# Expert matmuls in column tiles of 64 and 32 instead of 32 alone, with the hidden layer turned on TensorE

## The chip, the cores and the metric

One core of a Trainium2 chip runs the kernel. The metric is the device time of one execution in microseconds (us), the median of three runs. TensorE multiplies, VectorE (DVE), ScalarE (ACT) and GpSimd (POOL) do the rest, and SyncE (SP) issues the weight loads. SBUF holds the tiles, PSUM (the tile `PS`, 8 banks of 512 float32 columns in each of 128 partitions) takes what TensorE writes.

## The reference

The input is 256 tokens of 1024 float32 values. A first block of two layers runs (attention with three branches and a convolution, then a dense feed-forward layer in the first layer and a mixture of experts in the second), and a second block of two layers follows. The change touches the mixture of experts alone:

```python
def moe_swiglu(h, router, wg, wu, wd):            # 8 experts, each token goes to 2
    logits = (xt @ router).astype(jnp.float32)
    top_logit, top_e = lax.top_k(logits, TOP_K)
    gate = jax.nn.softmax(top_logit, axis=-1)
    ...                                           # tokens are grouped by expert, in blocks
    ys = lax.map(expert_block, (xs, blk_e))       # (silu(x @ wg[e]) * (x @ wu[e])) @ wd[e]
    ys = ys * slot_gate[:, None]
    out = jax.ops.segment_sum(ys, slot_tok, num_segments=n_tok + 1)[:n_tok]
```

`wg[e]` and `wu[e]` are 1024 x 3584, `wd[e]` is 3584 x 1024, all float32: 44 MB an expert, 352 MB in all.

## The kernel before

The kernel is written without a scheduler. Each engine has its own instruction stream, in the order of the code, and streams meet at semaphores. A stage of the model is a function (`moe(st)`) in the stream of each engine, and `Signal` objects such as `s_h` count through the stages.

**Weights.** All weights pass through `ring`, four slots of 2 MB. SyncE issues the loads in a fixed order and waits, before each, until the slot four places back has been used (`Ring.room`).

**Experts.** Every expert gets 96 token slots (`CAP`); a matmul with a 0/1 matrix gathers the tokens into `XEH` (the tile GS for experts 0 to 3, KZ for 4 to 7), transposed: 128 channels in the partitions, 96 slots in the columns, 8 blocks of channels. An overflow path takes more than 96 tokens an expert; it does not run with these inputs. The hidden width 3584 is walked in two rounds an expert, of 4 x 512 and 4 x 384 hidden units (`ROUNDS`, W = 512 or 384), so there are 16 rounds.

**One round on TensorE.** `wide("mg")` computes x @ wg into banks 0 to 2, then comes `down` of the round before, then `wide("mu")` computes x @ wu into banks 3 to 5. In `wide`, the stationary operand is 32 token slots (32 columns of the array), the moving one is W columns of weights. Four such matmuls go to the four 32-column strips of the array (output partitions 32j to 32j+31), each with another quarter j of the weights. The index t walks the three groups of 32 slots, c the 8 channel blocks, q the 4 ring slots. So PSUM holds hidden values as 32 tokens x 4 quarters in the partitions, and the quarters' columns are taken with a step (`(m j i)`) so that 32x32 block transposes give the operand that `down` needs.

**Between.** ScalarE takes the sigmoid of banks 0 to 2 into `HG` (tile QT, L1006), VectorE multiplies it by the gate (L1720) and by the up part (L1732), and turns `HG` into `HM` (tile R) by three 32x32 block transposes (`turned_h`, L1706), signal `s_htv`.

**Down.** `down(n)` multiplies `HM`, 32 token columns at a time, by the `wd` rows in the ring, 256 columns in each of the four strips, and adds over both rounds of an expert in banks 6 and 7. Each of the 28 blocks of 128 hidden units an expert takes 12 matmuls.

**Out.** ScalarE copies the sums to `YC` (`save_y`, L993). Twelve small DMAs, six issued by GpSimd (L725) and six by ScalarE (L999), lay the tokens into the partitions of `YS` (`rows_of`). `scatter` multiplies by the weighted 0/1 matrix `PT` into banks 3 and 4, and VectorE adds it to `X` (L1713). The scatter of an expert stands inside the next expert's first `down`.

All matmuls are issued through the helper `mm` on L1956; a float32 matmul appears as two instructions in the trace, a transpose as one.

Of the kernel before, what the change touches and what calls it, by code (L numbers as in the profile page):

```python
# [16 lines left out]
P = 128  # L17
# [5 lines left out]
NE = 8  # L23
# [107 lines left out]
def build(nc, A, out):  # L131
    with ExitStack() as ctx:
# [199 lines left out]
        s_h = signal("s_h", ffn1=14, moe=16, ffn2=11)  # L332
        s_dn = signal("s_dn", ffn1=12, ffn2=9)
# [93 lines left out]
        s_md = signal("s_md", moe=64)  # L427
        s_htv = signal("s_htv", moe=16)
        s_yc = signal("s_yc", moe=8)
        s_ys, s_ysa = signal("s_ys", moe=96 * NE), signal("s_ysa", moe=96 * NE)  # L430
# [110 lines left out]
        def rows_of(h, t):  # L541

            return YS[32 * t:32 * t + 32, 256 * h:256 * h + 256], YC[32 * h:32 * h + 32, 256 * t:256 * t + 256]

# [10 lines left out]
        def _(e):  # L555
# [13 lines left out]
            def ffn(st, F, wg, wu, wd):  # L569
# [6 lines left out]
                for j in range(F // 256):  # L576
                    if j + 1 < F // 256:
                        gu(j + 1)
                    if st == 4 and j == 0:
                        e.wait_ge(*s_ys(3, 96 * NE))  # L580
                        e.wait_ge(*s_ysa(3, 96 * NE))
# [16 lines left out]
            def moe(st):  # L598
# [7 lines left out]
                def down(n):  # L606
                    ex, f, W = ROUNDS[n]
                    for j in range(4):
                        src = A["moe_w_down"][0, ex][f + W * j:f + W * j + W, :].rearrange("(c p) n -> p c n", p=P)
# [41 lines left out]
        def _(e):  # L651
# [65 lines left out]
            def moe(st):  # L717

                for ex in range(NE):
# [3 lines left out]
                    for h in range(2):  # L723
                        for t in range(3):
                            e.dma_start(*rows_of(h, t)).then_inc(s_ys.sem, 16)  # L725
# [10 lines left out]
        def _(e):  # L736
# [238 lines left out]
            def moe(st):  # L975
# [11 lines left out]

                def save_y(ex):
                    e.wait_ge(*s_md(st, 8 * ex + 8))
                    if ex:  # L990
                        e.wait_ge(*s_ys(st, 96 * ex))
                        e.wait_ge(*s_ysa(st, 96 * ex))
                    e.activation(YC, PS[:, 6:8, :].rearrange("p h n -> p (h n)")[:, 0:768], ACT.Copy).then_inc(s_yc.sem, 1)  # L993
                    e.wait_ge(*s_yc(st, ex + 1))
                    if ex:
                        e.wait_ge(*s_sct(st, 2 * ex))
                    for h in (2, 3):
                        for t in range(3):
                            e.dma_start(*rows_of(h, t)).then_inc(s_ysa.sem, 16)  # L999

                gathered(0)
                for n, (ex, f, W) in enumerate(ROUNDS):
                    e.wait_ge(*s_mg(st, 4 * n + 4))
                    if n:
                        e.wait_ge(*s_htv(st, n))
# [7 lines left out]
                    if n and n % 2 == 0:  # L1013
                        save_y(ex - 1)
                save_y(7)
# [141 lines left out]
        def _(e):  # L1157
# [485 lines left out]
            def moe(st):  # L1643
# [57 lines left out]
                def turned_h(n):  # L1701

                    W = ROUNDS[n][2]
                    e.wait_ge(*s_h(st, n + 1))
                    for t in range(3):
                        w = e.transpose(HM[:, t, 0:W], HG[:, t, 0:W])  # L1706
                    w.then_inc(s_htv.sem, 1)
# [9 lines left out]
                for n, (ex, f, W) in enumerate(ROUNDS):  # L1717
                    h = HG[:, :, 0:W]
# [14 lines left out]
                    turned_h(n)  # L1733
# [992 lines left out]
```

## Time and profile before

| | us |
|---|---|
| median of three runs (2888.79 to 2889.78) | 2888.96 |
| the profiled execution's own time | 2888.96 |
| its span | 2887.1 |
| TensorE matmuls busy | 2789.7 (97%) |
| VectorE busy | 1265.7 (44%) |
| ScalarE busy | 412.7 (14%) |

The span runs from the first to the last instruction in the trace. "Busy" is the time in which at least one instruction of an engine runs. TensorE's matmuls overlap and their ends are modelled, so the difference between two starts says more than a duration. The mixture of experts is the stretch from about 689 to 1583 us. In the rows, `128*32 128x256` is a matmul with 128 rows by 32 columns of stationary operand and 128 x 256 of moving operand, and `PS<-ring,R` says that it writes PS and reads ring and R. "<-issue" is time in which an engine waited for nothing that the profile shows. A letter q behind an engine means its instruction queue.

### The profile page before, as it was taken

What the parts mean: (1) busy time and instruction counts of PE and PEld (TensorE: products, weight loads), DVE (VectorE), ACT (ScalarE), POOL (GpSimd) and SP (SyncE); (2) the same over time, 40 slices, a digit from 0 to 9 for tenths busy, and PEclk for the clock granted to TensorE, in tenths of its full rate; (3) what the DMA queues carried; (4) which work ended last, traced back from release to release, by engine and by line L of the source; (5) the groups of instructions that cost most, each with busy time, mean ns of one, the idle gap of its engine ahead of it and who ended that gap; (6) DMA issues with size and microseconds to landing.
All of it is one profiled execution on the core that took longest, in us unless ns stands there. A gap on an engine that the chain in (4) does not pass through costs nothing.

```text
span 2887.1 us, 50068 instructions
## 1 busy us (share of the span) xinstructions
PE 2789.7 (97%) x22470; PEld 1799.2 (62%) x22470; DVE 1265.7 (44%) x2292; ACT 412.7 (14%) x1055; POOL 153.2 (5%) x221
## 2 busy tenths in 40 slices
PE   6899999889999999999998999999999999999998
PEld 5567787544543443444434887586877887587876
DVE  4847775841011110110101676163776776163544
ACT  3530003530000000000000100241101100241001
POOL 5300003300000000000000000000000000000000
PEclk9899999989999999999999999999999999999999
DMA  6337774416999999999999775424874874514452
GB/s 206 117 117 263 265 246 150 144 59 236 407 387 403 395 406 383 390 405 390 393 403 328 237 261 180 168 81 151 272 264 150 288 263 160 189 64 155 154 168 81
DMA packets 288880, 705.56 MB, mean 244 GB/s; under 512 B 10055, under 2 KB 134744, under 8 KB 272277
## 3 DMA queue, kind: packets, MB, share of 16 engines
q1 hardware_dynamic: 245552, 622.39, 58.8%
q10 hardware_dynamic: 40340, 77.18, 7.7%
q8 instruction: 178, 2.92, 0.4%
q0 software_dynamic: 2768, 2.73, 0.4%
q14 instruction: 42, 0.34, 0.0%
HBM read 698.07 MB, written 1.05 MB: 242 GB/s over the span
## 4 chain that ended last, share of the span: by engine, by line
PE 92%; DVE 4%; DMA 3%; ACT 1%; issue 1%; ACTq 0%; DVEq 0%; SPq 0%
PE PS L1956 90%; DMA ring<-in_moe_w_up_dram 2%; DMA ring<-in_w_in_dram 1%; PE PS L1992 1%; DVE SM L1582 0%; PE PS L2602 0%; DVE PS L1580 0%; PE PS L2239 0%; DVE R L1603 0%; DVE SM L1165 0%; ACT R L940 0%; ACT R L757 0%; PE PS L2528 0%; ACTq L999 0%; DVE SM L1193 0%
## 5 line engine op out<-in xcount | busy, mean ns | idle before, releaser
L1956 PE MATMUL PS<-ring,R 128*32 128x256 f32 (+1 forms) x6304 | 703.8, 411 | 3.1 <-DVE R L1706 3.1
L1956 PEld LDWEIGHTS PS<-ring,R 128*32 128x32 f32 (+1 forms) x6304 | 349.6, 122 | 322.9 <-issue 213.4
L1956 PEld LDWEIGHTS PS<-XT,ring 128*128 128x128 f32 x2720 | 365.1, 192 | 55.8 <-issue 33.0
L1956 PE MATMUL PS<-XT,ring 128*128 128x128 f32 (+1 forms) x2720 | 392.0, 303 | 7.2 <-DMA ring<-in_w_in_dram 2.8
L1956 PE MATMUL PS<-ring,GS 128*32 128x512 f32 (+2 forms) x3200 | 294.5, 529 | 1.9 <-DMA ring<-in_moe_w_up_dram 1.1
L1956 PE MATMUL PS<-ring,KZ 128*32 128x384 f32 (+1 forms) x3072 | 291.2, 539 | 1.4 <-DMA ring<-in_moe_w_up_dram 1.3
L1956 PEld LDWEIGHTS PS<-ring,GS 128*32 128x32 f32 x3200 | 108.7, 110 | 183.7 <-issue 177.0
L1956 PEld LDWEIGHTS PS<-ring,KZ 128*32 128x32 f32 x3072 | 99.2, 110 | 189.1 <-issue 179.6
L1956 PE MATMUL PS<-R,ring 128*128 128x128 f32 x1856 | 216.7, 275 | 0.0
L1732 DVE TENSOR_TENSOR QT<-QT,PS 128x1536 f32<-128x1536 f32 (+1 forms) x16 | 24.9, 1554 | 426.9 <-PE PS L1956 426.9
L1956 PEld LDWEIGHTS PS<-R,ring 128*128 128x128 f32 x1856 | 211.9, 192 | 0.0
L1956 PE MATMUL PS<-ring,XT 128*128 128x512 f32 (+2 forms) x512 | 195.0, 541 | 0.0
L1956 PEld LDWEIGHTS PS<-ring,XT 128*128 128x128 f32 x512 | 97.0, 190 | 95.3 <-issue 89.9
L1720 DVE TENSOR_TENSOR QT<-QT,PS 128x1536 f32<-128x1536 f32 (+1 forms) x16 | 24.9, 1554 | 258.6 <-ACT QT L1006 258.6
L1307 DVE TENSOR_TENSOR QT<-QT,PS 128x256 f32<-128x256 f32 x147 | 61.3, 420 | 174.9 <-PE PS L1956 172.3
L1006 ACT ACTIVATE QT<-PS 128x1536 f32<-128x1536 f32 (+1 forms) x16 | 20.7, 1292 | 723.2 <-PE PS L1956 723.2
L1956 PE MATMUL PS<-R,M 128*128 128x128 f32 (+1 forms) x1024 | 121.1, 279 | 1.0 <-DVE R L1300 1.0
L1956 PEld LDWEIGHTS PS<-R,M 128*128 128x128 f32 (+1 forms) x1024 | 114.8, 190 | 3.9 <-issue 2.8
L1307 DVE TENSOR_TENSOR M<-QT,PS 128x256 f32<-128x256 f32 x205 | 80.5, 416 | 68.7 <-PE PS L1956 40.8
L845 ACT ACTIVATE KZ<-M 128x512 f32<-128x512 f32 x58 | 36.5, 629 | 511.9 <-DVE M L1307 511.9
L1956 PE MATMUL PS<-R,MT 128*128 128x128 f32 x864 | 100.9, 275 | 0.0
L1956 PEld LDWEIGHTS PS<-R,MT 128*128 128x128 f32 x864 | 98.6, 192 | 0.0
(343 smaller groups left out, 2601.7 us busy)
## 6 DMA issues: line engine op xcount, KB each, us to landing
ring<-in_moe_w_gate_dram SPq DMA_DIRECT2D x32, 2048.0 KB, 11.0
ring<-in_moe_w_up_dram SPq DMA_DIRECT2D x32, 2048.0 KB, 11.6
ring<-in_moe_w_down_dram SPq DMA_DIRECT2D x32, 2048.0 KB, 12.8
ring<-in_moe_w_gate_dram SPq DMA_DIRECT2D x32, 1536.0 KB, 11.0
ring<-in_moe_w_up_dram SPq DMA_DIRECT2D x32, 1536.0 KB, 9.6
ring<-in_moe_w_down_dram SPq DMA_DIRECT2D x32, 1536.0 KB, 10.0
ring<-in_ffn_wg_dram SPq DMA_DIRECT2D x44, 1024.0 KB, 5.4
ring<-in_ffn_wu_dram SPq DMA_DIRECT2D x44, 1024.0 KB, 8.0
```

Of the source, the lines that this page charges most:

```text
L845: e.activation(SIG, CQ[:, 0, :, :].rearrange("p q n -> p (q n)"), ACT.Sigmoid).then_inc(s_sig.sem, 1)
L1006: e.activation(HG[:, :, 0:W], PS[:, 0:3, 0:W], ACT.Sigmoid).then_inc(s_sig.sem, 1)
L1307: e.tensor_tensor(out, x, y, ADD).then_inc(s_cq.sem, 1)
L1720: e.tensor_tensor(h, h, PS[:, 0:3, 0:W], MUL).then_inc(s_silu.sem, 1)
L1732: e.tensor_tensor(h, h, PS[:, 3:6, 0:W], MUL).then_inc(s_h.sem, 1)
L1956: return e.matmul(o, lhsT, rhs, start=first, stop=last)
L1992: w = e.transpose(turn_bank(st, b, c), XS[b][:, c * P:c * P + P], ident)
```

## The change

The 96 token slots are no longer taken as three groups of 32, but as 64 and 32. In `wide`, slots 0 to 63 are a stationary operand of 64 columns; two matmuls go to the two halves of the array, for quarters j and j+2, so banks 0 and 1 (3 and 4) hold two quarters each, and bank 2 (5) holds the 32 others as before. In `down`, slots 0 to 63 take two matmuls of 512 columns instead of eight of 256. Within each ring slot the 64-column matmuls and the 32-column ones are issued together, in alternating order (`few`). The quarters' columns are contiguous now.

VectorE's block transposes go. TensorE turns `HG` by 128x128 transposes (`turn_h`) into banks 3 to 5, after half of the next round's gate phase (`mid`), and ScalarE (parts 0 and 2) and VectorE (part 1) copy them to `HM`. The `wd` rows are loaded with W/128 neighbouring rows in each partition. The twelve small DMAs become six, all issued by GpSimd. New signals `s_ht` and `s_hta` carry this, `s_ysa` goes.

```diff
@@ -606,7 +603,7 @@
                 def down(n):
                     ex, f, W = ROUNDS[n]
                     for j in range(4):
-                        src = A["moe_w_down"][0, ex][f + W * j:f + W * j + W, :].rearrange("(c p) n -> p c n", p=P)
+                        src = A["moe_w_down"][0, ex][f + W * j:f + W * j + W, :].rearrange("(p c) n -> p c n", c=W // P)
                         load(("md", n, j), (src, W // P, D, 0))
 
                 for n in range(16):
...
@@ -721,8 +718,10 @@
                     if ex:
                         e.wait_ge(*s_sct(st, 2 * ex))
                     for h in range(2):
-                        for t in range(3):
-                            e.dma_start(*rows_of(h, t)).then_inc(s_ys.sem, 16)
+                        e.dma_start(YS[0:64, 512 * h:512 * h + 512], YC[64 * h:64 * h + 64, 0:512]).then_inc(s_ys.sem, 16)
+                    for h in range(4):
+                        e.dma_start(YS[64:96, 256 * h:256 * h + 256],
+                                    YC[32 * h:32 * h + 32, 512:768]).then_inc(s_ys.sem, 16)
 
             setup()
             mix1(0, 0)
...
@@ -985,24 +984,25 @@
                         e.activation(XEH[hf][:, :, c, :], PS[:, B, 0:4 * CAP].rearrange("p (e n) -> p e n", e=4),
                                      ACT.Copy, scale=vcol("ffn_norm_g", 1, c)).then_inc(s_xea.sem, 1)
 
+                def turned_h(n):
+                    W = ROUNDS[n][2]
+                    for r in (0, 2):
+                        e.wait_ge(*s_ht(st, 3 * n + r + 1))
+                        e.activation(HM[:, r, 0:W], PS[:, 3 + r, 0:W], ACT.Copy).then_inc(s_hta.sem, 1)
                 def save_y(ex):
                     e.wait_ge(*s_md(st, 8 * ex + 8))
                     if ex:
                         e.wait_ge(*s_ys(st, 96 * ex))
-                        e.wait_ge(*s_ysa(st, 96 * ex))
                     e.activation(YC, PS[:, 6:8, :].rearrange("p h n -> p (h n)")[:, 0:768], ACT.Copy).then_inc(s_yc.sem, 1)
-                    e.wait_ge(*s_yc(st, ex + 1))
-                    if ex:
-                        e.wait_ge(*s_sct(st, 2 * ex))
-                    for h in (2, 3):
-                        for t in range(3):
-                            e.dma_start(*rows_of(h, t)).then_inc(s_ysa.sem, 16)
 
                 gathered(0)
                 for n, (ex, f, W) in enumerate(ROUNDS):
+                    if n:
+                        turned_h(n - 1)
                     e.wait_ge(*s_mg(st, 4 * n + 4))
                     if n:
-                        e.wait_ge(*s_htv(st, n))
+                        e.wait_ge(*s_ht(st, 3 * n))
                     e.activation(HG[:, :, 0:W], PS[:, 0:3, 0:W], ACT.Sigmoid).then_inc(s_sig.sem, 1)
                     if n == 0:
                         gathered(1)
...
@@ -1699,12 +1700,9 @@
                                         vcol("ffn_norm_g", 1, c), None, MUL).then_inc(s_xev.sem, 1)
 
                 def turned_h(n):
                     W = ROUNDS[n][2]
-                    e.wait_ge(*s_h(st, n + 1))
-                    for t in range(3):
-                        w = e.transpose(HM[:, t, 0:W], HG[:, t, 0:W])
-                    w.then_inc(s_htv.sem, 1)
+                    e.wait_ge(*s_ht(st, 3 * n + 2))
+                    e.tensor_copy(HM[:, 1, 0:W], PS[:, 4, 0:W]).then_inc(s_htv.sem, 1)
 
                 def scatter(ex, b):
                     e.wait_ge(*s_sct(st, 2 * ex + b + 1))
...
@@ -1715,6 +1713,8 @@
 
                 gathered(0)
                 for n, (ex, f, W) in enumerate(ROUNDS):
+                    if n:
+                        turned_h(n - 1)
                     h = HG[:, :, 0:W]
                     e.wait_ge(*s_sig(st, n + 1))
                     e.tensor_tensor(h, h, PS[:, 0:3, 0:W], MUL).then_inc(s_silu.sem, 1)
...
@@ -1730,7 +1730,7 @@
                     e.wait_ge(*s_silu(st, n + 1))
                     e.wait_ge(*s_mu(st, 4 * n + 4))
                     e.tensor_tensor(h, h, PS[:, 3:6, 0:W], MUL).then_inc(s_h.sem, 1)
-                    turned_h(n)
+                turned_h(15)
                 ahead(st + 1)
                 n = e.value_load(MOSTI[0:1, 0:1], min_val=0, max_val=S)
                 with e.If(n > CAP):
...
@@ -2369,29 +2369,50 @@
                 def expert_x(ex, c, lo, hi):
                     return XEH[ex // 4][:, ex % 4, c, lo:hi]
 
-                def wide(kind, n, bank, sig):
+                def wide(kind, n, bank, sig, mid=None):
 
 
                     ex, f, W = ROUNDS[n]
                     for q in range(4):
                         key = (kind, n, q)
-                        wt = rg.view(key, 2, 4 * W).rearrange("p c (m j i) -> p c j m i", j=4, i=32)
+                        wt = rg.view(key, 2, 4 * W)
                         e.wait_ge(*rg.landed[key])
                         if kind == "mg" and n in (0, 8):
                             e.wait_ge(*s_xea(st, n // 2 + q + 1))
                             e.wait_ge(*s_xev(st, n // 2 + q + 1))
-                        for c in (2 * q, 2 * q + 1):
-                            for t in range(3):
-                                for j in range(4):
-                                    w = mm(PS[32 * j:32 * j + 32, bank + t, 0:W], expert_x(ex, c, 32 * t, 32 * t + 32),
-                                           wt[:, c % 2, j, :, :], c == 0, c == 7)
+                        for few in (q % 2, 1 - q % 2):
+                            for c in (2 * q, 2 * q + 1):
+                                if few:
+                                    for j in range(4):
+                                        w = mm(PS[32 * j:32 * j + 32, bank + 2, 0:W], expert_x(ex, c, 64, 96),
+                                               wt[:, c % 2, j * W:j * W + W], c == 0, c == 7)
+                                    continue
+                                for k in range(2):
+                                    for J in range(2):
+                                        j = 2 * J + k
+                                        w = mm(PS[64 * J:64 * J + 64, bank + k, 0:W], expert_x(ex, c, 0, 64),
+                                               wt[:, c % 2, j * W:j * W + W], c == 0, c == 7)
                         w.then_inc(sig.sem, 1)
+                        if q == 1 and mid:
+                            mid()
+                def turn_h(n):
+                    nb = ROUNDS[n][2] // P
+                    e.wait_ge(*s_h(st, n + 1))
+                    for r in range(3):
+                        h = HG[:, r, 0:nb * P].rearrange("p (m c) -> p c m", c=nb)
+                        for c in range(nb):
+                            w = e.transpose(PS[:, 3 + r, c * P:c * P + P], h[:, c, :], ident)
+                        w.then_inc(s_ht.sem, 1)
 
                 def down(n):
                     ex, f, W = ROUNDS[n]
                     nb = W // P
                     first, last = n % 2 == 0, n % 2 == 1
+                    e.wait_ge(*s_hta(st, 2 * n + 2))
                     e.wait_ge(*s_htv(st, n + 1))
                     if first and ex:
                         e.wait_ge(*s_yc(st, ex))
...
@@ -2399,14 +2420,19 @@
                         key = ("md", n, j)
                         wt = rg.view(key, nb, D)
                         e.wait_ge(*rg.landed[key])
-                        for c in range(nb):
-                            on, off = first and j == 0 and c == 0, last and j == 3 and c == nb - 1
-                            at = (nb * j + c) * 32
-                            for t in range(3):
-                                for h in range(4):
-                                    w = mm(PS[32 * h:32 * h + 32, 6 + t // 2, t % 2 * 256:t % 2 * 256 + 256],
-                                           HM[:, t, at:at + 32], wt[:, c, 256 * h:256 * h + 256], on and t != 1, off and t != 0)
+                        for few in (j % 2, 1 - j % 2):
+                            for c in range(nb):
+                                on, off = first and j == 0 and c == 0, last and j == 3 and c == nb - 1
+                                if few:
+                                    at = c * P + 32 * j
+                                    for h in range(4):
+                                        w = mm(PS[32 * h:32 * h + 32, 7, 0:256], HM[:, 2, at:at + 32],
+                                               wt[:, c, 256 * h:256 * h + 256], on, off)
+                                    continue
+                                at = c * P + 64 * (j // 2)
+                                for h in range(2):
+                                    w = mm(PS[64 * h:64 * h + 64, 6, :], HM[:, j % 2, at:at + 64],
+                                           wt[:, c, 512 * h:512 * h + 512], on, off)
                         w.then_inc(s_md.sem, 1)
                         if first and ex and j in (0, 2):
                             scatter(ex - 1, j // 2)
...
@@ -2431,7 +2456,7 @@
                     else:
                         e.wait_ge(*s_xea(st, 2))
                         e.wait_ge(*s_xev(st, 1))
-                    wide("mg", n, 0, s_mg)
+                    wide("mg", n, 0, s_mg, (lambda: turn_h(n - 1)) if n else None)
                     if n == 0:
                         gather(1)
                         turn_p()
...
@@ -2442,6 +2467,7 @@
                         if n % 2 and n >= 3:
                             e.wait_ge(*s_xm(st, n - 1))
                     wide("mu", n, 3, s_mu)
+                turn_h(15)
                 down(15)
                 e.wait_ge(*s_most(st, 1))
                 n = e.value_load(MOSTI[0:1, 0:1], min_val=0, max_val=S)
```

TensorE's order before, from the first gate phase with a `down` behind it (round 1) to the next up phase; GS holds the tokens, R the turned hidden values:

```order
L1956 MATMUL PS<-ring,GS 32x384 x96
L1956 MATMUL PS<-ring,R 32x256 x192
L1956 MATMUL PS<-ring,GS 32x384 x96
L1956 MATMUL PS<-ring,GS 32x512 x96
L1956 MATMUL PS<-ring,R 32x256 x144
L1956 MATMUL PS<-ring,GS 32x512 x96
```

The same place of the changed kernel, as far as the first `down` (L2408 is the new transpose, C the identity, QT the tile of `HG`):

```order
L1956 MATMUL PS<-ring,GS 64x384 x8
L1956 MATMUL PS<-ring,GS 32x384 x16
L1956 MATMUL PS<-ring,GS 64x384 x8
L2408 MATMUL PS<-C,QT 128x128 x12
L1956 MATMUL PS<-ring,GS 64x384 x8
L1956 MATMUL PS<-ring,GS 32x384 x16
L1956 MATMUL PS<-ring,GS 64x384 x8
L1956 MATMUL PS<-ring,R 64x512 x8
L1956 MATMUL PS<-ring,R 32x256 x32
L1956 MATMUL PS<-ring,R 64x512 x16
L1956 MATMUL PS<-ring,R 32x256 x32
L1956 MATMUL PS<-ring,R 64x512 x8
```

Each phase of one kind of tile has become five pieces, with four changes between 64 and 32 columns, and the transposes stand in the middle of the gate phase. VectorE's order before, in rounds 0 and 1:

```order
L1732 TENSOR_TENSOR QT<-QT,PS 128x1536
L1706 STREAM_TRANSPOSE R<-QT 128x512 x3
L1720 TENSOR_TENSOR QT<-QT,PS 128x3x384
L1732 TENSOR_TENSOR QT<-QT,PS 128x3x384
L1706 STREAM_TRANSPOSE R<-QT 128x384 x3
```

And now:

```order
L1732 TENSOR_TENSOR QT<-QT,PS 128x1536
L1705 COPY R<-PS 128x512
L1720 TENSOR_TENSOR QT<-QT,PS 128x3x384
L1732 TENSOR_TENSOR QT<-QT,PS 128x3x384
L1705 COPY R<-PS 128x384
```

Three transposes on VectorE have become one copy, which now waits for TensorE.

## Rows read from the trace of the kernel before

**Rows 1.** The page: GB/s in the 40 slices; one DMA queue (packets, MB, share).
```profile
GB/s 206 117 117 263 265 246 150 144 59 236 407 387 403 395 406 383 390 405 390 393 403 328 237 261 180 168 81 151 272 264 150 288 263 160 189 64 155 154 168 81
...
q8 instruction: 178, 2.92, 0.4%
```

**Rows 2.** Windows of the stage: engines' busy us (x); TensorE clock, DMA share, GB/s.
```profile
1100.00:1200.00 100.00, 98.74 (x1280) 42.23 (x1276) 12.05 (x12) 3.40 (x3) 2.94 (x6) 1.00 0.99 395
...
sum 850.00, PE 847.56 PEld 371.37 DVE 89.38 ACT 24.90 POOL 20.73; mean PE 94.17 PEld 41.26 DVE 9.93 ACT 2.77 POOL 2.30
```

**Rows 3.** Waits of 700 to 1600 us: waiter <- waited for: us, times, longest.
```profile
ACT QT L1006 <- PE PS L1956: 701.7, 15, 59.8
...
PE PS L1956 <- DMA ring<-in_moe_w_up_dram: 2.3, 2, 1.3
...
SPq L564 <- PE PS L1956: 792.9, 184, 6.8
```

**Rows 4.** TensorE in order of time in a `down` with scatters: start, duration, what.
```profile
1173.78 5.36 PE L1956 MATMUL PS<-ring,R 128*32 128x256 f32 x96
1179.07 1.98 PE L1956 MATMUL PS<-R,XT 96*128 96x512 f32 x4
1180.98 10.57 PE L1956 MATMUL PS<-ring,R 128*32 128x256 f32 x192
1191.48 1.98 PE L1956 MATMUL PS<-R,XT 96*128 96x512 f32 x4
1193.39 5.39 PE L1956 MATMUL PS<-ring,R 128*32 128x256 f32 x96
1198.60 21.67 PE L1956 MATMUL PS<-ring,KZ 128*32 128x384 f32 x248
```

**Rows 5.** Lines by form, TensorE, 700 to 1600: xcount | busy us, mean ns.
```profile
L1956 PE MATMUL PS<-ring,R 128*32 128x256 f32 x5376 | 296.0, 379 | 3.1 <-DVE R L1706 3.1
L1956 PE MATMUL PS<-ring,KZ 128*32 128x512 f32 x1536 | 167.1, 592 | 1.4 <-DMA ring<-in_moe_w_up_dram 1.3
```

**Rows 6.** TensorE in order of time, in the second mix.
```profile
1938.73 1.09 PE L2602 MATMUL PS<-C,R 128*128 128x128 f32 x8
1939.76 1.08 PE L1956 MATMUL PS<-R 128*64 128x256 f32 x8
1940.77 3.72 PE L1956 MATMUL PS<-XT,ring 128*128 128x256 f32 x16
1944.33 1.04 PE L2602 MATMUL PS<-C,R 128*128 128x128 f32 x8
1945.30 1.08 PE L1956 MATMUL PS<-R 128*64 128x256 f32 x8
```

**Rows 7.** Lines by form, other engines, 700 to 1600.
```profile
L1706 DVE STREAM_TRANSPOSE R<-QT 128x512 f32<-128x512 f32 x24 | 15.2, 683 | 0.3
...
L805 ACT ACTIVATE GB<-PS 128x512 f32<-128x512 f32 x2 | 1.2, 600 | 0.8 <-PE PS L1956 0.8
```

**Rows 8.** The chain that ended last, one piece: start, us, what.
```profile
1944.49 0.87 PE PS L2602 x8
```

**Rows 9.** Lines by form, TensorE, whole span: one line of transposes.
```profile
L2239 PE MATMUL PS<-C,R 128*128 128x128 f32 x96 | 17.8, 335 | 14.6 <-ACT R L952 14.6
```

**Rows 10.** Order of time at the end of the stage, weight loads left out.
```profile
1552.73 1.35 DVE L1732 TENSOR_TENSOR QT<-QT,PS 128x1152 f32<-128x1152 f32 x1 [19.68 <-PE PS L1956]
...
1555.67 15.75 PE L1956 MATMUL PS<-ring,R 128*32 128x256 f32 x288 [3.08 <-DVE R L1706]
...
1572.32 4.61 ACTq L999 DMA_DIRECT2D R<-R  x6
1572.58 2.94 POOL L725 DMA_DIRECT2D R<-R  x6 [92.66 <-ACT R L993]
...
1579.16 5.46 PE L1956 MATMUL PS<-R,XT 96*128 96x512 f32 x6 [7.75 <-DMA R<-R]
```

**Rows 11.** Window of the second mix that holds 24 transposes.
```profile
1932.00:1946.00 14.00, 14.00 (x91) 11.09 (x88) 10.27 (x26) 7.33 (x22) 0.00 (x0) 1.00 0.00 1
```

More of the change, by code:

```diff
@@ L332, in build @@
         s_h = signal("s_h", ffn1=14, moe=16, ffn2=11)
+        s_ht = signal("s_ht", moe=48)
         s_dn = signal("s_dn", ffn1=12, ffn2=9)
@@ L427, in build @@
         s_md = signal("s_md", moe=64)
+        s_hta = signal("s_hta", moe=32)
         s_htv = signal("s_htv", moe=16)
         s_yc = signal("s_yc", moe=8)
-        s_ys, s_ysa = signal("s_ys", moe=96 * NE), signal("s_ysa", moe=96 * NE)
+        s_ys = signal("s_ys", moe=96 * NE)
         s_sct = signal("s_sct", moe=18)
@@ L539, in shift_of @@
             return MODC[:, l, 24 * k + c:24 * k + c + 1]
-        def rows_of(h, t):
-            return YS[32 * t:32 * t + 32, 256 * h:256 * h + 256], YC[32 * h:32 * h + 32, 256 * t:256 * t + 256]
         def score_bank(i):
@@ L580, in ffn @@
                         e.wait_ge(*s_ys(3, 96 * NE))
-                        e.wait_ge(*s_ysa(3, 96 * NE))
                     load(("dn", st, j), (wd[256 * j:256 * j + 256, :].rearrange("(c p) n -> p c n", p=P), 2, D, 0))
@@ L1732, in moe @@
                     e.tensor_tensor(h, h, PS[:, 3:6, 0:W], MUL).then_inc(s_h.sem, 1)
-                    turned_h(n)
+                turned_h(15)
                 ahead(st + 1)
@@ L2416, in scatter @@
                         e.wait_ge(*s_ys(st, 96 * ex + 96))
-                        e.wait_ge(*s_ysa(st, 96 * ex + 96))
                     elif ex < 7:
```

## The prediction

> **What bounds the kernel now.** I read the slices first, then the windows, the waits, and last the order in time inside the stage that the diff touches. That stage, the mixture of experts, is slices 11 to 21 and parts of their neighbours. There the DMA engines move 383 to 407 GB/s, far more than anywhere else [rows 1], and in the stretch from 1100 to 1200 us they have a share of 0.99 beside a TensorE that is busy for 98.74 of 100 us [rows 2]. So two things could bound the stage, and the argument turns on which.
>
> The windows from 700 to 1550 us show 847.56 us of busy TensorE in 850, which leaves 2.44 us of idle, and the granted clock of the stretch shown is 1.00 [rows 2]. The waits say the same from the other side: TensorE stood still for DMA in this stage for 2.3 us, while the queue that issues the weight loads stood waiting for TensorE to free a ring slot for 792.9 us [rows 3]. ScalarE waits for TensorE for 701.7 us in 15 places. TensorE is the bound, the loads are close behind it, and the other engines are far off.
>
> The end of a matmul is modelled, so "busy" could hide stalls; the starts exclude it. Each float32 matmul is two instructions, and one instruction from each of the four column tiles runs at the same time, as one group. The 48 groups of the `down` step between two scatters take 1180.98 to 1191.48, 0.219 us each with everything; the 24 groups before and after take 5.29 and 5.21 [rows 4]. Two passes of 256 columns at 2.4 GHz, the level of a granted 1.00, are 0.213. I use 0.216 for such a group. The array streams, with nothing to take out but 3 ns a group. Groups of 512 columns in `wide` average 0.435 (four times 167.1/1536) [rows 5], against 0.427 of streaming.
>
> **What the change does to the streaming.** Nothing. Of 96 token slots, 64 now go through two tiles of 64 columns and 32 through four tiles of 32. Per block of `wide` there were 3 x 2 groups of four; now there are 2 x 2 groups of two and 1 x 2 of four, each as long as before. That two tiles of 64 do run side by side is in the trace: in the second mix, 8 instructions of 128*64 with 256 columns go from 1939.76 to 1940.77, four pairs in 1.01 us [rows 6]; one after the other they would need 1.73. In `down`, 6 groups of 256 columns a block become 2 of 512 and 2 of 256: the same columns in two groups fewer. At 3 ns a group and 224 blocks that is 1.3 us; the averages, 0.220 (four times 296.0/5376) and 0.435 [rows 5], would give 2.4, but hold the drains below too. I take **-1.2**.
>
> **Mode changes in the array: +27.8.** Each of the 16 rounds has three phases (gate, `down`, up), and the new loops change between 64 and 32 columns four times in each: 192 changes, 96 each way, which the order shows as well. Before there were none. The trace prices them by the scatter, which is not tiled. Leaving 32: 24 groups take 5.29, less 24 x 0.216 = 5.18, so 0.11 us. Entering 32: 5.21 less 5.18, so 0.03 [rows 4]. Entering and leaving the whole array: four scatter matmul instructions take 1.91, less 4 x 0.429 = 1.72, so 0.19 to 0.20 [rows 4]. Entering and leaving 64: 1.01 less 4 x 0.216 = 0.86, so 0.15 [rows 6]. These fit a drain of 0.10 to 0.11 on leaving, plus the exposed weight load on entering, which grows with the columns: 0.03, 0.05, 0.10. So 32 to 64 costs 0.11 + 0.05 = 0.16, 64 to 32 costs 0.10 + 0.03 = 0.13, and 96 x 0.29 = 27.8 us. No row shows a direct change between 64 and 32. Bounds: nothing if it is free, and 192 x 0.20 = 38 if each cost what the untiled pair costs. I take the nearest rows, since all four kinds of change there pay.
>
> The trace thus has a drain at each change of column tiling. The Trainium skill, page "TensorEngine Tiling (Array Packing)", section "Key Properties", states it as a rule: "Mode switching requires drain". By that rule the change pays at every one of the 192 places; were only a change to the untiled array to drain, the rival below would hold.
>
> **Transposes on TensorE: +18.3, and +4.7 for their places.** VectorE's three block transposes a round go (x24 of 0.683 us in the rounds of 512 [rows 7], and as many of 384). They lay on an engine that waits, under the gate phase, and their going gives back nothing but once at the end. In their place TensorE turns 128x128 blocks, 3 x 4 or 3 x 3 a round, 21 an expert, 168 in all, in the middle of the gate phase, where it had no gap. Each is one instruction. Eight of them on L2602 stand in the chain at 0.87 us, 0.109 each [rows 8], so 168 x 0.109 = 18.3. The stationary side is HG read with a step of 3 or 4 elements, which no row shows. The floor is 0.109; the ceiling is L2239's mean of 17.8/96 = 0.185 [rows 9], 31 in all, 13 more. I take 0.109, from the transposes that stand in a row without waits, as these will. Each turn stands between 64-column groups: leave 64 (0.10), first transpose (0.06: 1938.73 to 1939.76 is 1.03 where 8 x 0.109 and a drain of 0.10 make 0.97, which is 1944.33 to 1945.30 [rows 6]), leave the whole array (0.10), enter 64 (0.05). That is 0.31, and 15 x 0.31 = 4.7; the sixteenth stands in the tail.
>
> **Waits that the change adds.** The turn waits for the product on VectorE (1.35 us in a round of 384 [rows 10], about a third more in one of 512), which ends under the first half of the gate phase, some 8 to 10 us long: hidden. The three copies out of PSUM (ScalarE 0.600 for 128x512, VectorE about the same [rows 7]) lie under the second half, and `down` then waits for them no longer. ScalarE's sigmoid and VectorE's silu are queued behind these copies; ScalarE alone waits 701.7 us for TensorE [rows 3]. Cost 0. Without that cover each round would pay some 2 us, 30 in all.
>
> **The tail.** Before the last `down`: product, VectorE's transposes, then the start at 1555.67, that is 1.59 after the product's end at 1554.08 [rows 10]. Now nine transposes (0.98), a first-weights delay and drain of some 0.25, and a copy of about 0.5, so **+0.2**. After it: ScalarE issues six DMAs until 1576.93 and POOL six until 1575.52; TensorE resumes at 1579.16 [rows 10]. Now POOL alone issues six, larger ones. If the landing follows the last issue as before, it comes 1.4 earlier: **-1.4** (0 if the bigger pieces eat it up).
>
> **Waits that go.** With TensorE slower by 5% of the stage, the loads gain slack, and the 2.4 us of idle go: **-2.4**. The new layout of the `down` weights gives each partition one run of 12 or 16 KB in place of rows of 4 KB. It can only matter if the loads bind.
>
> **The sum**: 27.8 + 18.3 + 4.7 + 0.2 - 2.4 - 1.2 - 1.4 = +46.0, on the profiled execution's own 2888.96 (span 2887.1 and 1.9 around it), which is also the median of the three runs: **2935 us**.
>
> **The rivals.**
> Free changes between 32 and 64. The 32-column tiles might empty one by one while the 64s load behind them. For it: no row has this pair. Against it: four other changes pay 0.10 or more. Price: -27.8, so 2907.
>
> Transposes dearer. The strided read, or the clock falling around them. Against it: the stretch from 1932 to 1946 us with 24 transposes has a granted clock of 1.00 [rows 11]. Price: +13 at 0.185 each, up to +18 at twice the price: 2948 to 2953.
> The Trainium skill, page "TensorE: Matmul & The Clock Gate", section "Part 4: PE-mode transpose", says that transposes do not keep the array at its full clock; the 1.00 of that stretch speaks against it.
>
> Loads turn bad. The queue whose packets are 16 KB (178 packets, 2.92 MB, 0.4% of 16 engines' span) moves 16 GB/s an engine, the weight loads in the stage 25 (395/16) [rows 1, 2]. If the `down` weights, a third of 352 MB, moved at 16 x 16 = 253 GB/s, they would take 464 us in place of 293, and the loads of the stage 1051 us against the 894 that the stage takes now (689 to 1583): near 3046. Against it: q8 carries instructions to elsewhere.
>
> Not slower. The loads, at a share of 0.99, set the pace, and what is added falls into waits of TensorE. It decides from the point where TensorE's true idle reaches the 51 us that are added. For it: the DMA share. Against it: 2.44 us of idle, and groups at 0.216 where streaming alone is 0.213. Time 2888.96 - 1.4 = 2887.6.
>
> **How the numbers follow.** Forecast 0.71, with its own range 2925 to 2943. Free changes 0.13 (2907), dearer transposes 0.09 (2950), bad loads 0.02 (3046), not slower 0.05 (2888). The range 2905 to 2953 takes in the first three. About 0.2% (5.8 us) is what a measurement of this kernel can tell from no change: slower 0.95, same 0.03, faster 0.02.
>
> **What would show it.** In the new profile the gate and up phases should hold gaps of 0.13 and 0.16 us between groups of 64 and 32 (start to start beyond streaming), twelve a round. The PE transposes should be x168 at 0.11 between starts. TensorE should wait for DMA nowhere in the stage, the DMA share should fall to about 0.94, and the stage should be longer by 46 us with nothing changed before 640 and after it. The forecast fails if the gaps at 32/64 are under 0.05, if transposes stand 0.2 apart, or if TensorE waits for ring slots.

## The result: slower by 1.7%

The changed kernel takes 2939.18 us in the median of four runs (2936.85 to 2940.97), the kernel before 2889.37 on the same chip. The ratio is 1.0169, with a 95% interval of 1.0151 to 1.0186, that is +49.8 us where +46.0 was forecast. The profiled execution took 2940.23 us. Its page begins so; the last row is GB/s in the 40 slices:

```profile
span 2938.3 us, 40877 instructions
...
PE 2841.6 (97%) x17902; PEld 1752.6 (60%) x17902; DVE 1248.9 (43%) x2260; ACT 430.1 (15%) x1087; POOL 153.6 (5%) x221
...
GB/s 203 115 115 267 277 230 159 115 58 297 377 365 384 367 386 355 368 392 357 372 380 353 233 260 217 163 117 115 243 273 184 249 269 186 159 85 154 155 163 81
```

TensorE issues 4568 instructions fewer (17902, and 22470 before) and is busy 52 us longer. In slices 11 to 21, inside the stage, the DMA engines moved between 383 and 407 GB/s before [rows 1] and move between 355 and 392 now. The windows, with the columns of [rows 2], the sum now over 700 to 1600:

```profile
1100.00:1200.00 100.00, 99.05 (x735) 35.80 (x731) 7.33 (x6) 4.44 (x6) 2.98 (x6) 1.00 0.94 371
...
sum 900.00, PE 897.50 PEld 327.41 DVE 73.17 ACT 41.32 POOL 21.06; mean PE 99.72 PEld 36.38 DVE 8.13 ACT 4.59 POOL 2.34
```

The share of the DMA engines in the same stretch went from 0.99 to 0.94, and TensorE's clock stays granted in full. The stage as a whole is best taken between two matmuls that both kernels have: the first gather of tokens (M,R) and the first scatter of the last expert (R,XT behind the DMAs). TensorE's order of time, first the kernel before, then the changed one:

```profile
642.94 12.07 PE L1956 MATMUL PS<-M,R 128*128 128x384 f32 x32 [0.47 <-DVE M L1677]
...
1579.16 6.39 PE L1956 MATMUL PS<-R,XT 96*128 96x512 f32 x8 [7.75 <-DMA R<-R]
```

```profile
642.88 12.09 PE L1956 MATMUL PS<-M,R 128*128 128x384 f32 x32 [0.47 <-DVE M L1678]
...
1629.40 6.85 PE L1956 MATMUL PS<-R,XT 96*128 96x512 f32 x8 [7.34 <-DMA R<-R]
```

That is 936.22 and 986.52 us, so 50.3 of the difference in span (51.2) lie inside the stage. The remaining 0.9 lies behind it. The code there is the same. A stretch at half the clock (granted 0.50 from 1625.6 to 1635.8) follows the wait of the tail, and it falls a little differently in every trace: the scatter takes 6.39 us before and 6.85 now.

**Where it went.** TensorE's order of time over one and a half rounds; a row lumps 64- and 32-column matmuls of one name together:

```profile
1135.56 1.30 PE L2408 MATMUL PS<-C,QT 128*128 128x128 f32 x9
1136.79 10.81 PE L1956 MATMUL PS<-ring,KZ 128*64 128x512 f32 x64
1147.43 16.23 PE L1956 MATMUL PS<-ring,R 128*64 128x512 f32 x144
1163.48 10.76 PE L1956 MATMUL PS<-ring,KZ 128*64 128x512 f32 x64
1175.19 18.84 PE L1956 MATMUL PS<-ring,KZ 128*64 128x512 f32 x128 [0.95 <-DMA ring<-in_moe_w_up_dram]
1193.96 1.73 PE L2408 MATMUL PS<-C,QT 128*128 128x128 f32 x12
1195.62 8.25 PE L1956 MATMUL PS<-ring,KZ 128*64 128x384 f32 x64
```

A turn is the transposes of one round. That of 9 takes 1.23 us until the next group starts, that of 12 takes 1.66. The `down` of a round of 384 takes from 1147.43 to 1163.48, 16.05 us: 24 groups of 512 columns and 24 of 256 are 24 x (0.429 + 0.216) = 15.48, which leaves 0.57 for four changes of tiling. The weight loads of TensorE (PEld) show the single change; each steady group loads the weights of the next one while it runs:

```profile
1149.15 0.14 PEld L1956 LDWEIGHTS PS<-ring,R 128*64 128x64 f32 x2 [0.29 <-issue]
1150.10 2.32 PEld L1956 LDWEIGHTS PS<-ring,R 128*32 128x32 f32 x48 [0.81 <-issue]
...
1152.83 0.20 PEld L1956 LDWEIGHTS PS<-ring,R 128*64 128x64 f32 x4 [0.41 <-issue]
1153.31 0.14 PEld L1956 LDWEIGHTS PS<-ring,R 128*64 128x64 f32 x2 [0.29 <-issue]
```

The load at 1149.15 is the last one for a pair of 64s. That pair starts one group later, at 1149.58, and ends its streaming at 1150.01. The first load for the 32s comes at 1150.10: it was not drawn ahead, it waited for the drain, 0.1 us. The twelve groups of 32s then take until 1152.83, 2.73 in place of 12 x 0.216 = 2.59, which is 0.03 for the first load and 0.11 for the drain behind. Entering the 64s costs 0.05: the next load is at 1153.31, 0.48 later where 0.43 is steady. Over the whole stage the starts give, beyond the time of the columns alone (0.427 us for a group of 512): 64 to 32, 0.102 + 0.027 us; 32 to 64, 0.116 + 0.053. With 96 of each that is 28.6 us. Each of the four numbers still holds the 2.5 ns that a steady group pays as well; without them the changes cost **27.7 us**.

The waits from 700 to 1640 us, for TensorE and for the queue of the weight loads (waited for: us, times, longest):

```profile
PE PS L1956 <- DMA ring<-in_moe_w_up_dram: 2.5, 2, 1.5
...
SPq L562 <- PE PS L1956: 849.1, 185, 7.3
```

They answer to [rows 3], in a stage that is 50 us longer: the queue waits 849.1 us for room where it waited 792.9, yet TensorE's own waits for the loads have not gone. The tail, in order of time:

```profile
1602.50 1.35 DVE L1732 TENSOR_TENSOR QT<-QT,PS 128x1152 f32<-128x1152 f32 x1 [20.36 <-PE PS L1956]
...
1603.91 1.30 PE L2408 MATMUL PS<-C,QT 128*128 128x128 f32 x9 [1.53 <-DVE QT L1732]
...
1605.79 16.28 PE L1956 MATMUL PS<-ring,R 128*64 128x512 f32 x144 [0.58 <-ACT R L991]
...
1623.22 1.03 POOL L721 DMA_DIRECT2D R<-R  x2 [97.17 <-ACT R L997]
1624.24 1.96 POOL L723 DMA_DIRECT2D R<-R  x4
```

From the end of the product (1603.85) to `down` it takes 1.94 us, where it took 1.59 [rows 10]. The wait for the last DMAs is 7.34 where it was 7.75. The last of them is issued by 1626.20, and TensorE resumes at 1629.40, 3.20 us later; before, it resumed 2.23 us after the last issue (1576.93 and 1579.16 [rows 10]).

### The profile page after: what moved, and what is told of

It is laid out like the page before. It is cut to its first block, busy times and chain, and to the rows that moved or that the text cites. A ratio compares the mean times of both kernels' runs of the same rounds, so it can differ in the third digit from the quotient of the medians.

```text
span 2938.3 us, 40877 instructions
## 1 busy us (share of the span) xinstructions
PE 2841.6 (97%) x17902; PEld 1752.6 (60%) x17902; DVE 1248.9 (43%) x2260; ACT 430.1 (15%) x1087; POOL 153.6 (5%) x221
## 4 chain that ended last, share of the span: by engine, by line
PE 92%; DVE 4%; DMA 2%; ACT 1%; issue 1%; POOL 0%; DVEq 0%; SPq 0%; ACTq 0%
PE PS L1956 90%; DMA ring<-in_moe_w_up_dram 1%; DMA ring<-in_w_in_dram 1%; PE PS L2408 1%; PE PS L1992 1%; DVE SM L1583 0%; PE PS L2628 0%; DVE PS L1581 0%; PE PS L2239 0%; DVE R L1604 0%; DVE SM L1166 0%; ACT R L939 0%; ACT R L756 0%; PE PS L2554 0%; DMA R<-R 0%
## 5 line engine op out<-in xcount | busy, mean ns | idle before, releaser
L1956 PE MATMUL PS<-ring,R 128*32 128x256 f32 (+2 forms) x3616 | 711.7, 489 | 0.6 <-ACT R L991 0.6
L1956 PEld LDWEIGHTS PS<-ring,R 128*32 128x32 f32 (+2 forms) x3616 | 286.9, 137 | 383.9 <-issue 352.6
L1956 PE MATMUL PS<-ring,GS 128*64 128x384 f32 (+4 forms) x2176 | 305.4, 527 | 2.4 <-DMA ring<-in_moe_w_up_dram 1.5
L1956 PE MATMUL PS<-ring,KZ 128*64 128x512 f32 (+3 forms) x2048 | 301.4, 543 | 1.0 <-DMA ring<-in_moe_w_up_dram 1.0
L1956 PEld LDWEIGHTS PS<-ring,GS 128*32 128x32 f32 (+1 forms) x2176 | 103.2, 122 | 199.2 <-issue 191.7
L1956 PEld LDWEIGHTS PS<-ring,KZ 128*64 128x64 f32 (+1 forms) x2048 | 99.7, 123 | 196.8 <-issue 191.4
L991 ACT ACTIVATE R<-PS 128x512 f32<-128x512 f32 (+1 forms) x32 | 17.4, 544 | 639.9 <-PE PS L2408 639.9
```

What stands on the lines that cost most here:

```text
L991: e.activation(HM[:, r, 0:W], PS[:, 3 + r, 0:W], ACT.Copy).then_inc(s_hta.sem, 1)
L1956: return e.matmul(o, lhsT, rhs, start=first, stop=last)
```

## The experiments

Eight kernels ran, in other sessions than the result. The kernel before was slower there (2894.08 and 2892.88 in the median, between 2888 and 2897), so times are given with their ratio to it, and the fine comparison is made by the traces, with the same two marks as above. Two things move these marks without belonging to the experiments: the first gather takes 12.0 us or, where more of it falls into a stretch at half the clock, up to 13.4 (granted clock from 643 to 655 us: 0.88 in the changed kernel, 0.84 and 0.82 where it takes 12.7 and 13.4); and in two kernels such a stretch falls into the last `down`.

**Transposes on TensorE alone.** The kernel before, all tiles 32 columns wide and with its twelve small DMAs; the edit in short:

```diff
 # TensorE, wide: as before, but contiguous quarters, and the turn after two ring slots
-  wt[:, c % 2, j, :, :], c == 0, c == 7)
+  wt[:, c % 2, j * W:j * W + W], c == 0, c == 7)
   w.then_inc(sig.sem, 1)
+  if q == 1 and mid:
+      mid()                                  # turn_h(n - 1) of the changed kernel
 # TensorE, down
-  at = (nb * j + c) * 32
+  at = c * P + 32 * j
 # copies of the turned parts, signals and layout of the down weights as in the change
```

> The kernel before with 32-column tiles everywhere and its twelve small DMAs, but with the hidden layer turned on TensorE in the middle of the gate phase and the new layout of the down weights. Theory A (every change between column tilings drains, transposes cost their own time): no 64-column tiles, so only the turns are paid. From the trace of the changed kernel a turn of 12 is 1.66 us and one of 9 is 1.23 us from the first transpose to the next group; with leaving 32 (0.12) and entering 32 (0.03) that is 8 x 1.80 + 7 x 1.37 = 24.0, the last one in the tail +0.4: 24.4 us above before, 2914. Rival B (the changes between 64 and 32 are cheap, and what costs is the turn, the copies or the new loads): nearly the whole loss of 50 us, 2930 or more.

Measured: 2922.35 us, ratio 1.0102 (1.0086 to 1.0119). Its marks and its wait for loads:

```profile
644.67 12.08 PE L1966 MATMUL PS<-M,R 128*128 128x384 f32 x32 [0.47 <-DVE M L1688]
...
1609.64 5.68 PE L1966 MATMUL PS<-R,XT 96*128 96x512 f32 x8 [9.25 <-DMA R<-R]
```

```profile
PE PS L1966 <- DMA ring<-in_moe_w_up_dram: 4.2, 6, 1.3
```

964.97 us, 28.75 above before. Of these, 1.9 are more waits for the loads (4.2 against 2.3 in [rows 3]) and 1.5 a longer wait for the last DMAs (9.25 against 7.75). The 25.3 left are near theory A's 24.4. The 24.4 left the longer waits out: as a whole, the median is 28.3 above that of before on the same chip. Rival B wanted 41 or more and falls: the turn is about half of the loss.

**Tiles alone.** The changed kernel without transposes, so that `HM` is a plain copy of `HG`:

```diff
 # ScalarE, parts 0 and 2 (VectorE part 1 in the same way)
-  e.wait_ge(*s_ht(st, 3 * n + r + 1))
-  e.activation(HM[:, r, 0:W], PS[:, 3 + r, 0:W], ACT.Copy)
+  e.wait_ge(*s_h(st, n + 1))
+  e.activation(HM[:, r, 0:W], HG[:, r, 0:W], ACT.Copy)
 # TensorE
-  wide("mg", n, 0, s_mg, (lambda: turn_h(n - 1)) if n else None)
+  wide("mg", n, 0, s_mg)
```

> The changed kernel without any transposes: HM is a plain copy of HG (ScalarE two parts, VectorE one), so the hidden layer is not turned and the expert outputs are not those of the reference; all matmuls have the same shapes and tiles. Theory A: 192 changes between 64 and 32 columns cost 96 x 0.129 + 96 x 0.169 = 28.6, less 1.2 for 448 groups fewer and some 0.8 in the tail: 26.6 above before, 2916. Rival B: within 5 us of before, 2890 to 2894.

Measured: 2917.48 us, ratio 1.0085 (1.0068 to 1.0102), 24.6 us.

```profile
642.34 12.77 PE L1956 MATMUL PS<-M,R 128*128 128x384 f32 x32 [0.47 <-DVE M L1678]
...
1607.47 6.29 PE L1956 MATMUL PS<-R,XT 96*128 96x512 f32 x8 [7.38 <-DMA R<-R]
```

965.13 us, 28.9 above before, where 26.6 was expected. Three things are on top: 0.7 in the first gather (12.77 where it took 12.07), 0.8 more waits for loads (3.1 us), and some 1.6 from a halved clock at the start of the last `down`, behind a wait of 2.5 us for the copies. Its window (busy us, granted clock, DMA share, GB/s):

```profile
1582.00:1585.00 3.00, 2.76 (x8) 0.51 0.94 360
```

Without them 25.8 are left. Rival B, within 5 us of before, is out. The two halves together are 57.6; less their own extra waits and clock (1.9 + 1.5 + 0.7 + 0.8 + 1.6) they are 51.1, against 50.3 for the change. By the medians on one chip they are 28.3 + 23.4 = 51.7, against 49.8. The loss is the sum of two costs, and to within 1 or 2 us they do not interact.

**Nearly twice the changes of tiling** (355 in place of 192):

```diff
-  for few in (q % 2, 1 - q % 2):             # wide; in down: (j % 2, 1 - j % 2)
+  for few in (0, 1):                         # in both
```

> The changed kernel with the order 64 then 32 in every ring slot instead of alternating, the same matmuls otherwise. 64 to 32 happens 192 times instead of 96; 32 to 64 192 times, less 14 that fall on a scatter and 15 on a turn, 163 instead of 96. Theory A: 96 x 0.129 + 67 x 0.169 + 0.6 for dearer turns and scatters = 24.3 more than the changed kernel, 2963. Rival B (a change is hidden, or the drain is paid once per phase): the changed kernel's time, 2939.

Measured: 2960.47 us, ratio 1.0232 (1.0215 to 1.0249).

```profile
641.52 13.46 PE L1956 MATMUL PS<-M,R 128*128 128x384 f32 x32 [0.88 <-DVE M L1678]
...
1652.55 6.22 PE L1956 MATMUL PS<-R,XT 96*128 96x512 f32 x8 [7.45 <-DMA R<-R]
```

1011.03 us, 24.5 above the changed kernel, with the same matmuls in another order; 24.3 was expected. That the two agree so closely is luck. The first gather took 13.46 us where it took 12.09, and the last `down` ran into a stretch at half the clock, which the changed kernel has not (columns as above):

```profile
1627.00:1630.00 3.00, 3.00 (x10) 0.50 0.79 315
```

Without these (1.4 and 1.7 us), and with 1.0 for waits for loads that this kernel did not have (1.5 against 2.5), 22.4 are left. The medians differ by 21.3, the ratios by 18; the profiled execution, 2963.70, was the slowest of its four. So about nine tenths of the expected price is paid by the trace and the medians, and three quarters by the ratios. The price is paid at each change, and a rival in which it is hidden or paid once a phase falls.

**Half the changes**, in short:

```diff
+  part(0, 0); part(1, 0)                     # 64 columns, ring slots 0 and 1
+  if mid: mid()
+  part(0, 1); part(1, 1)                     # 32 columns, both signal their slot
+  part(2, 1); part(3, 1)                     # 32 columns, slots 2 and 3
+  part(2, 0); part(3, 0)                     # 64 columns, both signal their slot
```

> The changed kernel with two ring slots taken together: 64-column matmuls of slots 0 and 1, then all 32-column ones, then the 64-column ones of slots 2 and 3, so two changes a phase instead of four, and the turn stands at one of them. Theory A: 48 x 0.298 + 15 x 0.155 = 16.6 less than the changed kernel, 2922.5, if the loads keep up (slot 3 is needed 3.5 us earlier and slot 0 comes free 3.5 us later in each phase). Rival B: the changed kernel's time. Rival C (the loads are so close behind that they bind as soon as slots come free later): fewer gaps between tiles, but waits of TensorE for the ring instead, and a time at or above 2935.

Measured: 2993.06 us, ratio 1.0343 (1.0322 to 1.0365): the slowest of all. Rival C holds. TensorE's waits for loads:

```profile
PE PS L1956 <- DMA ring<-in_moe_w_up_dram: 33.9, 22, 3.4
...
PE PS L1956 <- DMA ring<-in_moe_w_gate_dram: 9.7, 10, 1.3
...
PE PS L1956 <- DMA ring<-in_moe_w_down_dram: 6.3, 7, 1.9
```

They were 2.5 us and are 49.9, in 39 places. The windows (busy us, granted clock, DMA share, GB/s) lose both idle time and, in some of them, clock:

```profile
800.00:900.00 100.00, 94.43 (x662) 0.98 0.90 354
900.00:1000.00 100.00, 92.66 (x690) 0.97 0.88 345
```

One of the longer waits and what follows:

```profile
947.86 15.80 PE L1956 MATMUL PS<-ring,GS 128*32 128x512 f32 x80 [3.39 <-DMA ring<-in_moe_w_up_dram]
```

```profile
948.00:951.00 3.00, 3.00 (x16) 0.50 1.03 424
951.00:955.00 4.00, 4.00 (x22) 0.96 0.67 276
```

After 3.39 us without work the clock is granted at 0.50, the level of 1.2 GHz, and it is back at 0.96 in the mean of the next stretch. Of the seven waits of 2.8 to 3.4 us in this stage five were followed by 0.50, and so was one of 1.9 us; behind the waits that ended at 1205 and 1331 us the clock stayed at 1.00. The six stretches are some 20 us at 0.50 together, which costs 10 us (an estimate). A late load can be paid again in the clock. At the same time the share of the DMA engines fell to 0.90 and 0.88: TensorE waited although the engines had time to spare, because the next load may be issued only when its slot comes free, and slots now came free in pairs and late.

**Without the pressure of the loads.** Three kernels load about half of each expert slot (of `down`, 2 rows in 4 or in 3) and compute with what stood in the rest:

```diff
-  load((kind, n, q), (src, 2, 4 * W, 0))
+  load((kind, n, q), (src[:, 0:1, :], 1, 4 * W, 0))
-  load(("md", n, j), (src, W // P, D, 0))
+  load(("md", n, j), (src[:, 0:2, :], 2, D, 0))
```

> The kernel before with about half of the bytes of every expert weight load left out (one of two channel blocks of gate and up, 2 of 4 or of 3 rows a partition of down; the rest of the slot keeps old numbers, so the output is not the reference's). TensorE's work and order are unchanged and no load is near. Theory A: only the 2.4 to 3.3 us of waits for loads go, 2886 on a chip where before is 2889, ratio 0.999. Rival (DMA paces the stage, or shares something with TensorE): clearly below, 2880 or less.

> The changed kernel with the same halves of the loads left out (output not the reference's). Theory A: the waits for loads (2.5 to 3 us) go and nothing else, ratio to before 1.016. Against before_thin the difference is TensorE's own: changes of tiling 28.6, turns 24.1, tail 0.4 - 0.4, groups -1.2: 51.5 us. Rival (part of the loss is contention with the loads, for instance by their new layout): a difference below 45.

> The version with two changes of tiling a phase instead of four, with the same halves of the loads left out (output not the reference's). Theory A with rival C of the run before (its 50 us above the changed kernel were waits for the ring and the halved clock behind them): 16.6 us below after_thin, with 96 direct or merged changes. If grouping two slots costs by itself: at or above after_thin.

Measured: 2886.32 (ratio 0.9978, 0.9969 to 0.9988), 2938.21 (1.0156, 1.0140 to 1.0173) and 2923.10 (1.0101, 1.0085 to 1.0118). The marks of the three, in this order:

```profile
643.29 12.01 PE L1956 MATMUL PS<-M,R 128*128 128x384 f32 x32 [0.47 <-DVE M L1677]
...
1575.86 6.44 PE L1956 MATMUL PS<-R,XT 96*128 96x512 f32 x8 [7.72 <-DMA R<-R]
```

```profile
643.47 12.05 PE L1956 MATMUL PS<-M,R 128*128 128x384 f32 x32 [0.47 <-DVE M L1678]
...
1626.84 6.69 PE L1956 MATMUL PS<-R,XT 96*128 96x512 f32 x8 [7.40 <-DMA R<-R]
```

```profile
642.55 12.77 PE L1956 MATMUL PS<-M,R 128*128 128x384 f32 x32 [0.47 <-DVE M L1678]
...
1612.19 5.74 PE L1956 MATMUL PS<-R,XT 96*128 96x512 f32 x8 [8.99 <-DMA R<-R]
```

932.57, 983.37 and 969.64 us. Between the first two the medians differ by 51.9 and the stages by 50.8, where theory A had 51.5 from TensorE alone (50.6 with 27.7 for the changes). The loss has nothing to do with the loads. Before_thin is 3.7 us under the kernel before within the stage, as the waits for loads are gone. The ratio says 6.3, more than the 0.999 of theory A and, at the edge of its interval, the 2880 of the rival; the traces explain no more than 3.7 of it. With half of the changes the median falls by 15.1, the stage by 13.7, where 16.6 was expected; this kernel lost 1.6 in a longer wait for the last DMAs and 0.7 in a first gather of 12.77 us, and without them the gain is 16.0. With full loads the same order took 2993.06 where it takes 2923.10 here: those 70 us were the loads' alone. The waits for loads (49.9) and the clock behind them (10) are 60 of them; the rest is not assigned.

**A turn of contiguous columns.**

```diff
-  h = HG[:, r, 0:nb * P].rearrange("p (m c) -> p c m", c=nb)
+  h = HG[:, r, 0:nb * P].rearrange("p (c m) -> p c m", c=nb)
 # down weights again with rows of 4 KB
-  .rearrange("(p c) n -> p c n", c=W // P)
+  .rearrange("(c p) n -> p c n", p=P)
```

> The changed kernel with the turn reading contiguous columns of HG and the down weights laid out as before (rows of 4 KB). Theory A': the step of 3 or 4 elements in the stationary operand is what makes transposes start 0.121 us apart instead of 0.109: 168 x 0.012 = 2.0 us less than the changed kernel, and 0.109 in the trace. Rival (transposes out of QT, or between column tiles, are dearer whatever the step): 0.121 again. Rival (the rows of 12 and 16 KB helped the loads): more waits of TensorE for the ring than the changed kernel's 2.5 us.

Measured: 2938.21 us, ratio 1.0154 (1.0137 to 1.0171). A gain of 2 us is below what the runs can tell. The stage takes 984.73 us (1627.95 less 643.22), 1.8 less than the changed kernel's, and the order of time shows where:

```profile
1134.68 1.20 PE L2408 MATMUL PS<-C,QT 128*128 128x128 f32 x9
1135.81 10.81 PE L1956 MATMUL PS<-ring,KZ 128*64 128x512 f32 x64
...
1191.81 1.53 PE L2408 MATMUL PS<-C,QT 128*128 128x128 f32 x12
1193.27 8.25 PE L1956 MATMUL PS<-ring,KZ 128*64 128x384 f32 x64
```

```profile
PE PS L1956 <- DMA ring<-in_moe_w_up_dram: 2.9, 4, 1.1
```

12 transposes take 1.46 us until the next group where they took 1.66, and 9 take 1.13 where they took 1.23. Over 8 and 7 turns that is 2.3 us. Between two transposes in the middle of a turn the starts are 0.109 us apart, where they were 0.114 with a step of 3 elements and 0.122 with a step of 4; the weight load of each takes 0.14 us where it took 0.20. The first transpose of a turn takes 0.165 until the second starts, where it took 0.22. The step in the stationary operand was the cause, not the place. The waits for loads are 2.9 against 2.5 us: the layout of the `down` weights changes nothing that can be seen.

## Why the prediction was right, and where it missed

The direction, the mechanism and the size hold: 2939 where 2935 was forecast. By its steps:

- **Mode changes, +27.8.** Measured 27.7, or 28.6 with the 2.5 ns that any group pays. The price of a change between 64 and 32 columns, which no row of before showed, was put together from two other pairs of tilings, and its parts came out as 0.102, 0.027, 0.116 and 0.053 where 0.10, 0.03, 0.11 and 0.05 were used. The first rival (free changes) is out by the weight loads above and by the experiments on their number.
- **Transposes, +18.3 and +4.7.** Measured 24.1 (8 x 1.81 + 7 x 1.38, with leaving and entering the 64s) against 22.0 for these fifteen. The term mis-sized is the 0.109 of one transpose, and with it the 0.06 for the first: the step in the columns of HG makes them 0.114 or 0.122 each, and 0.11 for the first. With contiguous columns the fifteen turns cost 21.9 (8 x 1.611 + 7 x 1.284), the forecast. The prediction named the step as unseen and stayed at the floor. It also counted the nine transposes of the last turn twice, 1.0 us, once in the 168 and once in the tail. The second rival was right in kind and too large in size. The clock of a turn is full:

```profile
1193.90:1195.70 1.80, 1.80 (x16) 1.62 (x16) 0.46 (x1) 0.60 (x1) 0.00 (x0) 1.00 1.02 423
```

- **The waits that go, -2.4.** Wrong. TensorE waited 2.5 us for loads after the change, as before it. Five per cent of slack did not do away with them: the other kernels that load all and release each slot in turn have 1.5 to 4.2, and only those with half-sized loads have none. They are moments in which a load is late, not a rate that is too low by a little; what makes single loads late stays open.
- **The tail, +0.2 and -1.4.** The first was 0.35. The second was 0.4. The step that failed is that the landing follows the last issue as before. The last issue did come 1.4 earlier (4.64 us behind the copy to `YC` before, 3.27 now), but TensorE resumed 3.20 us behind it, where it had been 2.23. Already before, the last DMA of GpSimd's queue landed 2.85 us after its issue and ScalarE's 2.10, and the one that is left is GpSimd's. From the last issue to TensorE's start it was 3.0 to 3.3 us in five of the seven kernels with six DMAs, and 4.9 and 5.0 in the two with half of the changes; what makes it so long stays open.
- **Copies and added waits, 0.** Held: no wait of TensorE on them but in the tail.
- **Groups, -1.2.** Not seen by itself. A steady group costs 2.5 ns beyond streaming, and 448 are gone, which makes 1.1.
- **Loads turn bad, not slower.** Neither came. The `down` loads kept the rate, and TensorE was the bound all along.
- **The signs.** The gaps, the DMA share of 0.94 and the spacing of the transposes are as said. That TensorE waits for DMA nowhere in the stage is not, and by its own words the forecast fails if TensorE waits for ring slots; the 2.5 us in two places cost about what the 2.3 did before the change.

So the terms as measured are 27.7 + 24.1 + 0.35 + 0.2 - 1.1 - 0.4 = 50.9 (the 0.2 is what the waits for loads grew by), where the stage grew by 50.3. The +46.0 was short of it by 2.6 for waits that stayed, 2.1 for the transposes and 1.2 in the tail; the 1.0 counted twice made good a part of that.

## What to carry to other kernels

Price a new tiling by what it does at its seams. Streaming did not change at all here, while 192 seams of 0.15 us and 168 transposes of 0.11 to 0.12 made the kernel slower by 50 us, on an engine that had 2 us of idle to hide them in. An existing trace prices a seam that it does not contain: subtract steady groups from the distance of two starts, for each pair of tilings that is there. And fewer instructions are no gain on an engine that streams; before grouping work to save seams, look at which ring slot comes free later.

## What the runs showed of the hardware

- Between two column tilings (128x64 and 128x32, the rows unchanged), weight loads are not drawn ahead. The change costs a drain of 0.10 us out of 64 and 0.12 out of 32 columns, and then the first weight load, in proportion to its columns: 0.027 us for 32, 0.053 for 64, 0.107 for 128 (the first matmul of a scatter). This agrees with the sentence "Mode switching requires drain" of the Trainium skill, page "TensorEngine Tiling (Array Packing)", section "Key Properties".
- In a row of float32 transposes one starts 0.109 us after the one before it where the stationary operand is contiguous, 0.114 where it is read with a step of 3 elements and 0.122 with a step of 4.
- In float32, two tiles of 64 columns and four of 32 stream alike: with 512 moving columns each, a group takes 0.429 us either way.
- Five of seven waits of 2.8 to 3.4 us within dense work were followed by a clock of 0.50, two were not; a late load can cost more than its wait.
